# Products without readers on TensorE, and another order around the last latents of a hybrid encoder layer

**Trace summary.** How to read it: one execution, slowest core, us unless ns; L and a number is a source line. 1 busy time by engine, 2 the same in 40 slices (tenths; PEclk the granted TensorE clock), 3 DMA queues, 4 the chain that set the end, 5 groups by cost and what they waited for, 6 DMA issues and landing times.

```text
span 2023.2 us, 27626 instructions; the slowest of 8 cores (2003.0 to 2023.2 us)
## 1 busy us (share of the span) xinstructions
PE 1833.3 (91%) x9024; PEld 827.6 (41%) x9024; DVE 1328.4 (66%) x1461; ACT 1247.8 (62%) x1279; POOL 377.3 (19%) x586
## 2 busy tenths in 40 slices
PE   4676699999899999999997758999988999999998
PEld 2322244444444444444552223444344444444443
DVE  3779764433878898854546996444268898888222
ACT  4699889998354444522537997999934544444111
POOL 4500201232211111101330011013232111111000
PEclk8887799999999999999998878999999999999999
DMA  9300100032835545426452000000365455453333
GB/s 233 45 1 0 32 12 20 19 58 63 238 102 63 56 55 63 55 57 218 167 116 54 1 16 22 20 17 20 82 175 178 50 60 63 50 60 63 105 104 104
DMA packets 142139, 147.54 MB, mean 73 GB/s; under 512 B 100912, under 2 KB 107824, under 8 KB 142000
## 3 DMA queue, kind: packets, MB, share of 16 engines
q0 software_dynamic: 109728, 47.07, 19.3%
q1 hardware_dynamic: 32272, 98.71, 15.0%
HBM read 156.89 MB, written 33.69 MB: 94 GB/s over the span
## 4 chain that ended last, share of the span: by engine, by line
PE 78%; ACT 6%; issue 5%; DVE 5%; DMA 3%; POOL 1%; DVEq 0%; SPq 0%; ACTq 0%; POOLq 0%
PE ps L785 30%; PE ps L801 15%; PE ps L701 11%; PE ps L726 11%; PE ps L582 3%; PE ps L570 2%; PE ps L539 2%; DVE h1t L1412 1%; PE ps L605 1%; DMA w_in_f<-w_in 1%; DMA den_rows<-drc 1%; ACT ra L1029 1%; ACT a L1051 1%; PE ps L682 1%; DMA rden<-den_rows 1%
## 5 line engine op out<-in xcount | busy, mean ns | idle before, releaser
L785 PE MATMUL ps<-hnT,wupb 128*128 128x512 bf16 x2816 | 608.8, 379 | 2.7 <-ACT hnT L1087 2.7
L1077 ACT ACTIVATE PT<-ps 128x1536 bf16<-128x1536 f32 x342 | 469.3, 1477 | 35.8 <-PE ps L701 30.9
L785 PEld LDWEIGHTS ps<-hnT,wupb 128*128 128x128 bf16 x2816 | 275.2, 98 | 333.9 <-issue 3.0
L1096 ACT ACTIVATE acc<-ps,CST 128x1024 f32<-128x1024 f32 x176 | 211.3, 1201 | 273.3 <-PE ps L785 273.3
L701 PE MATMUL ps<-QT,KT 96*128 96x512 bf16 x1024 | 282.5, 384 | 3.5 <-ACT QT L1061 3.5
L726 PE MATMUL ps<-PT,VA 128*128 128x512 bf16 x1024 | 279.7, 381 | 4.3 <-DVE KT L1356 2.2
L1434 DVE SCALAR_TENSOR_TENSOR acc<-ps,CST,acc 128x1023 f32<-128x1023 f32 (+1 forms) x176 | 225.3, 1280 | 51.9 <-ACT acc L1096 47.2
L1438 DVE SCALAR_TENSOR_TENSOR acc<-ps,CST,acc 128x1023 f32<-128x1023 f32 (+1 forms) x176 | 225.8, 1283 | 18.7 <-DVE acc L1434 0.5
L1742 POOL DMA_DIRECT2D wupb<-w_up x88 | 78.1, 894 | 466.9 <-PE ps L785 418.6
L1144 ACT ACTIVATE ysq<-yo 128x1024 bf16<-128x1024 f32 x32 | 33.8, 1056 | 208.2 <-DVE yo L1458 208.2
L801 PE MATMUL ps<-wdbA,actT 128*128 128x512 bf16 x704 | 160.1, 379 | 0.0
(11 more groups left out here) (177 smaller groups left out, 2291.8 us busy)
## 6 DMA issues: line engine op xcount, KB each, us to landing
wupb<-w_up POOLq DMA_DIRECT2D x88, 256.0 KB, 5.1
xt<-x SPq DMA_DIRECT2D x32, 512.0 KB, 7.9
xr<-x SPq DMA_DIRECT2D x32, 512.0 KB, 5.6
out<-h1t SPq DMA_DIRECT2D x32, 512.0 KB, 3.8
hr<-out SPq DMA_DIRECT2D x32, 512.0 KB, 5.1
out<-yo SPq DMA_DIRECT2D x32, 512.0 KB, 3.5
rden<-den_rows SPq DMA_DIRECT2D x64, 128.0 KB, 2.8
wdbA<-w_down POOLq DMA_DIRECT2D x22, 256.0 KB, 5.9
```

Source lines behind the costliest of these rows:

```text
L785: i = e.matmul(bank(part * 4 + t), wupb[j % 2][:, k, part * 128:(part + 1) * 128], hnT[:, k, t * 512:(t + 1) * 512], start=k == 0, stop=k ...
L1077: e.activation(out=PT[u % 3][:, 0:n, :], in_=PS[:, 3 * (u % 2):3 * (u % 2) + n, :], func=AF.Exp).then_inc(*EXPD.tick(s, u))
L1096: i = e.activation(out=acc[part][:, hf * HT:(hf + 1) * HT].rearrange("p (a b) -> p a b", a=2), in_=PS[:, part * 4 + hf * 2:part * 4 + hf * ...
```

**Timings so far.**

- time before, median of 3 runs: 2023.08 us (2021.78 to 2024.93)
- the profiled execution's own time: 2025.04 us
- span of its slowest core (core 5): 2023.2 us
- spans of all cores: 2003.0 to 2023.2 us
- TensorE busy: 1833.3 us (91%)
- VectorE busy: 1328.4 us (66%)
- ScalarE busy: 1247.8 us (62%)
- chain that ended last: PE 78%, ACT 6%, issue 5%, DVE 5%, DMA 3%, POOL 1%

**Computes.**

```python
def layer(x):                                   # x: 16 x 2048 x 1024, f32
    proj = rms_norm(x) @ w_in                   # 1440 columns: lru_x, lru_g, q_lat 256, kv_lat 128, k_rope 32
    xc = depthwise_conv(lru_x, 4 taps)
    for direction in (forward, reverse):
        r, i = sigmoid(block_diag(xc, w_a)), sigmoid(block_diag(xc, w_x))
        log_a = -8 * r * softplus(-lam)
        h_sum += linear_scan(exp(log_a), sqrt(1 - exp(2 * log_a)) * i * xc)
    y_lru = gelu(lru_g) * h_sum
    q = rms_norm(q_lat) @ w_uq                  # 8 heads, 64 + 32 rope
    kv = rms_norm(kv_lat) @ w_ukv               # 8 heads, k 64, v 64
    y_mla = softmax(q @ k.T / sqrt(96)) @ v     # over all 2048 keys
    h = x + concat(rms_norm(y_lru), rms_norm(y_mla)) @ w_o
    u = depthwise_conv(rms_norm(h) @ w_up, 3 taps)          # 2 x 2816 columns
    return final_rms_norm(h + (silu(u_gate) * u_val) @ w_down)
```

**Patch.** Three things change. (1) TensorE gets matmuls whose results nobody reads: six (128x512) after the first two transposes of x of s = 0, and, in both sequences, nine among the value products ahead of the first scores, five of them behind v product 7. (2) In s = 0, VectorE does the taps of group 0's second half and both casts ahead of the normalizing of latents 6 and 7; ScalarE takes the second half's first tap ahead of the last token copy; TensorE puts each gate product of group 0 ahead of one of the last two transposes of latents, which now go to bank 3. (3) The one-element activation that brings in ScalarE's table ahead of group 0 is a Tanh instead of an Exp, in both sequences.

```diff
+    def lat_bank(s, q):
+        return 3 if q == 7 or (s == 0 and q == 6) else 7
...
             def lat_transpose(s, q):
-                pb = bank16(3 if s > 0 and q == 7 else 7)
+                pb = bank16(lat_bank(s, q))
                 if q > 0:
                     e.wait_ge(*LTE.at(s, q - 1))
-                if s > 0 and q == 7:
+                if lat_bank(s, q) == 3:
                     e.wait_ge(*CV.at(s, 0, 1, 2))
...
                     elif gi == 1:
-                        e.wait_ge(*LTE.at(s, 7))
+                        e.wait_ge(*LAT.at(s, NB - 1))
+                        e.wait_ge(*LTE.at(s, 5))
...
+            def fill(n):
+                for _ in range(n):
+                    e.matmul(bank(1), w_ukv_b[:, 0:128], ckvT[:, 0:512], start=True, stop=True)
...
                     x_transpose(s, 0)
                     x_transpose(s, 1)
+                    for _ in range(6):
+                        e.matmul(bank(0), IDENT[:, :], xn[0][0][:, 0:512], start=True, stop=True)
                     for n in range(NB):
                         token_mm(s, n)
...
+                    e.wait_ge(*WREST.at(s, "gates"))
+                    lru_gates(s, 0, 0, 0)
                     lat_transpose(s, 6)
+                    lru_gates(s, 0, 0, 1)
                     lat_transpose(s, 7)
-                    e.wait_ge(*WREST.at(s, "gates"))
                 for c in range(4):
-                    if s == 0 or c > 0:
+                    if c > 0:
                         lru_gates(s, c, 0, 0)
                         lru_gates(s, c, 0, 1)
...
                 v_mm(s, 4)
+                e.wait_ge(*KEA.at(s, 3))
+                fill(1)
                 k_mm(s, 7)
+                fill(1)
                 for v in range(5, NB):
                     v_mm(s, v)
+                    if v < 7:
+                        fill(1)
                     if v == 7:
+                        fill(5)
                         e.wait_ge(*KPED.at(s, 7))
                         e.wait_ge(*QTE.at(s, 3))
                         e.wait_ge(*KEA.at(s, 5))
                         score(s, 0)
...
# ScalarE
-                e.activation(out=WARM, in_=MHALF, func=AF.Exp).then_inc(*TBL.tick(s, at))
+                e.activation(out=WARM, in_=MHALF, func=AF.Tanh if at == 0 else AF.Exp).then_inc(*TBL.tick(s, at))
...
                     for n in range(NB):
+                        if n == NB - 1:
+                            lru_tap2(s, 0, 1)
                         token_evacuate(s, n)
...
-                        if n == NB - 1:
-                            lru_tap2(s, 0, 1)
...
# VectorE
             def lat_evacuate(s, q):
-                pb = bank16(3 if s > 0 and q == 7 else 7)
+                pb = bank16(lat_bank(s, q))
...
-                    lat_normalize(s, 6)
                     lat_evacuate(s, 5)
-                    lru_tap(s, 0, 1, 0)
-                    lru_tap(s, 0, 1, 1)
-                    lat_normalize(s, 7)
-                    lat_evacuate(s, 6)
-                    lru_tap(s, 0, 1, 2)
+                    for m in range(3):
+                        lru_tap(s, 0, 1, m)
                     lru_cast(s, 0, 0)
                     lru_cast(s, 0, 1)
+                    lat_normalize(s, 6)
+                    lat_normalize(s, 7)
+                    lru_ix(s, 0, 0, 0)
+                    lat_evacuate(s, 6)
+                    lru_ix(s, 0, 0, 1)
                     lat_evacuate(s, 7)
-                    lru_ix(s, 0, 0, 0)
-                    lru_ix(s, 0, 0, 1)
```

**Predicted.** Bounds taken: VectorE at 81 to 92 us of s = 0, and TensorE's cold clock (0.50) at the attention starts. Group 0's 2.7 us plus 7.2 from attention gave 9.9 us, likeliest 2013 us, range 2007 to 2020.

**After the run.** The kernel needs nearly the same time, 0.43% less.

The changed kernel takes 2014.99 us against 2023.59 us before (medians of six runs each on one chip): a ratio of 0.9957, 95% interval 0.9944 to 0.9970, 8.6 us faster. Two of its runs and one of before, in which the cores of a die ran at a lower clock, count in the medians but not in the ratio.

A forecast was written before the change was run, and what follows sets the result against it.

The forecast's parts named there:

- the likeliest case: First scores and value products of attention, both sequences: 3.6 us gained per sequence, within 2.5 to 5.5.
- the term: Attention starts: five products fill TensorE's 1.75 us gap at full clock; 3.6 us per sequence, twice, 7.2 us.
- the step to the products for gelu: Group 0, s = 0: first tanh about 4.9 us earlier, products for gelu near 94.1 instead of 96.78, 2.7 us.
- the one behind it: Group 0, s = 0, from products for gelu to the end: only 2.7 us of the tanh's 4.9 reach the end.
- counted as a gain alone: Ahead of group 0's first tanh: Tanh puts ScalarE's 1.28 us table load into idle time, part of 4.9 us.
- neutral, as forecast: Start of s = 0: six products end about 1 us after the weights arrive, in a transfer-bound stretch; worth nothing.

**Why the prediction was right, and where its sum was off.**

- **The main cause is the clock at the two attention starts.** The forecast was that five products behind v product 7 fill TensorE's idle time and keep the first scores at full clock, worth 2.5 to 5.5 us per sequence, 3.6 the likeliest. That happened: from the first scores to the first product with values every core of both sequences takes 6.9 to 7.0 us, where seven of eight took 9.8 before, and the granted clock there is 1.00 instead of 0.50. With the same products cut to 8 columns, so that instructions, order and waits stay, it is 9.8 us again on five of eight cores in the first sequence and all in the second, and the kernel takes 2023.6 us, the time before. The products alone in the old kernel gave ratios of 0.9975 (0.9945 to 1.0005) and 0.9961 (0.9942 to 0.9979) in two runs, the rest of the change alone 0.9989 (0.9976 to 1.0002).
- **It was worth more than the likeliest case: the term was too small.** Measured are 2.55 + 2.3 = 4.9 us in the first sequence and 2.5 + 2.0 = 4.5 in the second, instead of 3.6. The 3.6 weighed in that the clock could fall again while value products wait for VectorE's copies, since TensorE is sparse there, which would have left only 3 us. It fell in none of the 16 cases (eight cores, two sequences) of the changed kernel's profile.
- **Group 0 of the first sequence: the step to the products for gelu was right, the one behind it was short.** The forecast was a first tanh 4.9 us earlier, of which only 2.7 us would reach the end, as the products for gelu wait for the last latent transposes. The tanh came 4.8 us earlier, and the products went from 16.65 to 14.06 us behind the last token product, 2.6 us. But another 1.6 us came behind them (110.4 to 108.8), so 4.2 us reached the end of the four groups. Before, ScalarE was the later one: on the slowest core its gelus followed its exponentials and a table load without idle time, at 104.03 us, while the first product for them had started at 96.78. Now the last of the gelus wait for the products (0.70 and 1.13 us on the slowest core), and these became shorter too: on five of eight cores the 32 products take 7.1 us, at a granted clock of 1.00, where they took 7.6 to 8.9 us before, at 0.50 for 1.1 to 3.7 us of the first 7. On the other three, the slowest core among them with 8.37 us, they still take 8.1 to 8.8 us, and from the first to the last product for gelu it is 109.3 to 110.5 us there against 108.0 to 108.4. That the gates and transposes now stand close ahead of these products, and so keep the clock, is an inference that no run tests by itself.
- **The Tanh activation was counted as a gain alone; in the second sequence it costs.** There the functions in front of it leave a table active that holds tanh, so that it loads nothing, and the set with the exponential is loaded for 1.28 us behind the tanhs, on ScalarE's chain: 114.25 us from first to last product for gelu instead of 112.1. With Exp put back in the second sequence alone the load was back in idle time and this stage took 112.6 us; the kernel took 2012.54 us, which the scatter of the runs doesn't tell from 2014.99. In the first sequence it is the other way round: there the Exp ran without a load, the tanh behind it needed one, and naming Tanh moved that load into idle time. The Trainium skill ("ScalarE: Activation LUTs", section on table sets) lists tanh both in the set of exp and in that of sigmoid, and says to batch calls by set; the trace of the second sequence agrees: one load of 1.28 us serves tanh and exp where Exp was the warm-up, and where it was Tanh behind other functions, tanh needed no load and exp did.
- **The six products at the start are neutral, as forecast.** Without them the kernel took 2013.21 us, ratio 0.9954 against 0.9957 with them.
- **The sum.** Forecast 2.7 + 7.2 = 9.9 us. Measured on the mean of the cores: 4.2 from group 0 and 9.4 from attention, less 2.1 for the table, less 3.1 in the output projections and the stretch between (73.2 to 74.1, 505.6 to 506.6, 73.3 to 74.5), less 0.7 for the rest (0.8 of it ahead of group 0), about 7.7 us; the timed runs say 8.6. So 2013 against 2014.99 us came out of a term that was too small and losses that were not in it.
- **What stays open.** Of the 3.1 us, 2.1 lie in the two output projections, where a dip of the clock recurs: on core 3 it was 0.66 from 515 to 525 us after, and 0.83 from 525 to 535 before, where the 64 one-column products of the group norms stand. How long it lasts differed from core to core before too (71.5 to 75.9 us for the same projection). In the first sequence the runs show no pattern: 73.4 to 74.1 us on the mean in the five profiles with full-width products, 73.2 to 74.3 in the three without. In the second they do: 73.9 to 74.6 us with them, and a dip to 0.50 on 39 of 40 cores, against 72.1 to 73.3 us and a dip on 8 of 24 cores without. So there the products' gain of 4.5 us comes with a loss of some 1 to 2 us in the next stage, which the forecast had no term for; why is not known.

The Trainium skill ("TensorE: Matmul & The Clock Gate", Part 1) says that half rate is the default and that activity releases it. The trace agrees: 0.50 behind an idle time of 1.75 us, 1.00 when products fill it.

**What to carry to other kernels.**

- Where a granted clock of 0.50 stands behind a short wait and the stage behind it is on the chain of waits, products without readers into a free PSUM bank, sized to end just ahead of the wait's end, buy the stage at full clock; here nine of 512 columns gave 4.5 to 4.9 us each time, of which the output projection of the second sequence lost 1 to 2 again. Test such a gain with the same instructions at a few columns.
- A warm-up activation must name the function whose set holds all that follows it, judged by what was active ahead of it: the choice that hid a 1.28 us load in one place exposed it in another.
- When a reorder frees one engine, ask at each later point which engine comes last: the tanh started 4.8 us earlier, 2.6 us of it reached the first product for gelu, and 4.2 us the end of the groups, since the gelus had waited for ScalarE and not for these products.

**What the runs showed of the hardware.**

In the profile before, one core was at full clock by itself: TensorE's timeline of core 6 before the change.

```profile
238.84 0.81 PE L701 MATMUL ps<-QT,KT 96*128 96x512 bf16 x3 [1.50 <-ACT QT L1061]
...
245.74 0.81 PE L726 MATMUL ps<-PT,VA 128*128 128x512 bf16 x3 [1.05 <-DVE VA L1341]
```

It had waited 1.50 us and stayed at 1.00, where core 5 fell to 0.50 over 1.75 us; in both sequences it took 6.9 us, and its span was 2003.0 us against 2013.3 to 2023.2 of the others. The length of the wait alone does not decide: with the products cut to 8 columns cores fell to 0.50 over 1.53 and 1.56 us, and in the changed kernel without any product of the kind one core fell over 1.59 us and another stayed at 1.00 over 1.60. The same program, therefore, came out on either side, core by core, and with the products no core fell in the profile after: the spans of its cores lie within 2003.7 to 2013.8 us.

The level of 0.81 on cores of one die was unexpected. In the repeated run of the old kernel with the nine products (core 0):

```profile
246.00:252.00 6.00, 3.81 (x13) 1.25 (x13) 4.53 (x7) 3.25 (x3) 0.00 (x0) 0.81 0.00 0
252.00:300.00 48.00, 47.51 (x191) 19.97 (x188) 24.64 (x44) 36.49 (x26) 4.58 (x6) 0.79 0.04 12
300.00:400.00 100.00, 99.61 (x475) 44.72 (x475) 41.01 (x85) 91.60 (x66) 13.13 (x15) 0.93 0.06 17
```

Its die's median span was 2029.7 us, that of the other 2010.6. The Trainium skill ("TensorE: Matmul & The Clock Gate", Part 1) tells of a peak-current limiter that takes a whole die to 13/16 of 2.4 GHz once three of its cores run dense matmuls. The figure agrees with 0.81; but here it came in pairs of cores: to 0 and 1 alone between 21 and 340 us, to 2 and 3 alone from 135 to 298 us and, in another run, from 1869 us on, and once to both pairs, in the first run of the old kernel with the nine products, from 1115 and from 1122 us. No core showed it in the profile before or after. Cores 0 and 1 did from about 100 to 260 us in the run with 8-column products and in the one without the six products at the start. Every such stretch that reached an attention start had begun 95 us or more ahead of the products there, so these can't have set it off; what does stays open.
